# PEER value table: coefficients as the stationary operand, 512-wide rows as the moving one, results by token

### What does this kernel compute?

```python
def peer(h, wq, subkeys, u_tab, v_tab):
    ...                                   # experts, gates: (512 tokens, 128 picks)
        u = jnp.take(u_tab, eb, axis=0)
        vv = jnp.take(v_tab, eb, axis=0)
        act = jax.nn.gelu(jnp.einsum('tkd,td->tk', u, xb), approximate=False)
        return jnp.einsum('tk,tkd->td', gb * act, vv)
...
        x = x + peer(h2, peer_wq[l], peer_subkeys[l], peer_u[l], peer_v[l])
```

### Which lines change?

In the V stage the coefficients of 128 tokens become the stationary operand and 512 features of the V rows move: 6 results (3 token tiles, 2 halves), in 6 banks, of 3 passes each. The dense x is turned by token and added into these banks by 24 transposes through TensorE, and the own x by 8 more into banks 6 and 7, all after chunk 120; the 8 transposes of the own sums go. VectorE adds the own sums to the own x in one instruction and the own tokens are stored as soon as that is done. At the end ScalarE and VectorE each copy three banks, and 6 stores of 256 KB write the dense output by token.

```diff
@@ -2072,6 +2072,8 @@
 
 
     H, K, N = PH, TOPK, PK
+    HALF = D // 2
+    OWN_TOKENS = slice(0, P)
     RING, ROWS_AHEAD = 4, 5
     U0, V0 = 16, 16 + N
     CHUNKS = V0 + N
@@ -2164,10 +2166,19 @@
                 "hot_ready", "gated", "gates_mm", "gates_sb", "dots", "acted", "weighed", "adds", "summed", "coef_ready",
                 "coef_highs", "coef_lows", "out_ready", "stored"))
         indexed, spread_ready, looked_up = m.sem("pe_indexed"), m.sem("pe_spread_ready"), m.sem("pe_looked_up")
-        done_out = m.sem("pe_done_out")
+        done_out = [m.sem(f"pe_done_out{i}") for i in range(2)]
+        x_turned, own_out = m.sem("pe_x_turned"), m.sem("pe_own_out")
         gl_out, gl_in, gt_in, table_out = ([m.sem(f"pe_{x}{i}") for i in range(2)] for x in ("gl_out", "gl_in", "gt_in", "table_out"))
         row_in = [m.sem(f"pe_row{i}") for i in range(ROWS_AHEAD)]
         block = own.enter_context(nc.Block(no_gpsimd_drain=True))
+
+        def dense_tokens(t):
+            return slice((t + 1) * P, (t + 2) * P)
+
+        def y_dense(i):
+            return xT[:, i + 2, :]
+
+        y_own = xT[:, 0:2, :].rearrange("p a t -> p (a t)")
 
         def v_slab(n):
 
@@ -2190,10 +2201,12 @@
                     first = 4 * v_slab((g - V0) // 4) + g % 4
                     src = d.v_rows[first * P:(first + 1) * P, :]
                 sp.dma_start(raw[:, g % RING, :], src).then_inc(raw_in[g % RING], 16)
-            for k in range(DC):
-                sp.wait_ge(done_out, k + 1)
-                sp.dma_start(d.out[:, k, :], xT[:, k, :]).then_inc(stored, 16)
-            sp.wait_ge(stored, 16 * DC)
+            sp.wait_ge(own_out, 1)
+            sp.dma_start(d.out[OWN_TOKENS, :], y_own).then_inc(stored, 16)
+            for i in range(6):
+                sp.wait_ge(done_out[i % 2], i // 2 + 1)
+                sp.dma_start(d.out[dense_tokens(i // 2), i % 2 * HALF:(i % 2 + 1) * HALF], y_dense(i)).then_inc(stored, 16)
+            sp.wait_ge(stored, 16 * 7)
 
         @block.gpsimd
         def _(pool):
@@ -2299,20 +2312,24 @@
                 wait_low(pe, g)
                 if j == 0:
                     pe.wait_ge(coef_lows, n + 1)
-                for k in (3, 4, 5, 6, 7, 0, 1, 2) if v == 0 else range(DC):
-                    at = slice(k * P, (k + 1) * P)
-                    if v == 0 and k == 0:
+                for i in (3, 4, 5, 0, 1, 2) if v == 0 else range(6):
+                    t, half = i // 2, slice(i % 2 * HALF, (i % 2 + 1) * HALF)
+                    own = slice(t * P, (t + 1) * P)
+                    if v == 0 and i == 0:
                         pe.wait_ge(bank_free, V0)
-                    mm = three_passes(pe, m.bank[k][:, P:T], [high[:, slot, at], low[:, slot, at]],
-                                      [coef_high[n % 2][:, j, :], coef_low[n % 2][:, j, :]], v == 0, v == N - 1)
+                    mm = three_passes(pe, m.bank[i][:, :], [coef_high[n % 2][:, j, own], coef_low[n % 2][:, j, own]],
+                                      [high[:, slot, half], low[:, slot, half]], v == 0, v == N - 1)
                     if v == N - 1:
                         mm.then_inc(out_ready, 1)
                 if v < N - 1:
                     mm.then_inc(done, 1)
-                if v == N - 2:
-                    pe.wait_ge(summed, 1)
-                    for k in range(DC):
-                        pe.matmul(m.bank[k][:, 0:P], sums[:, 0, k * P:(k + 1) * P], m.ident, start=False, stop=False)
+                if v == N - 8:
+                    for t in range(TT):
+                        for k in range(DC):
+                            out = m.bank[6 + k // 4 if t == TT - 1 else 2 * t + k // 4][:, (k % 4) * P:(k % 4 + 1) * P]
+                            mm = pe.matmul(out, xT[:, k, OWN_TOKENS if t == TT - 1 else dense_tokens(t)], m.ident,
+                                           start=(t == TT - 1), stop=(t == TT - 1))
+                    mm.then_inc(x_turned, 1)
 
         @block.scalar
         def _(act):
@@ -2441,6 +2458,11 @@
                     if V0 + 4 * n + j + RING < CHUNKS:
                         split(V0 + 4 * n + j + RING)
 
+            act.wait_ge(x_turned, 1)
+            for i in range(0, 6, 2):
+                act.wait_ge(out_ready, i + 1)
+                act.activation(y_dense(i), m.bank[i][:, :], ACT.Copy).then_inc(done_out[0], 1)
+
         @block.vector
         def _(dve):
             chain = lambda instruction: m.chain(dve, instruction)
@@ -2634,12 +2656,15 @@
                     row += 1
                     if row == N:
                         dve.wait_ge(adds, N)
-                        dve.tensor_tensor(sums[:, 0, :], sums[:, 0, :], sums[:, 1, :], ALU.add).then_inc(summed, 1)
+                        chain(dve.tensor_tensor(sums[:, 0, :], sums[:, 0, :], sums[:, 1, :], ALU.add))
+                if v == N - 2:
+                    dve.wait_ge(x_turned, 1)
+                    dve.tensor_tensor(y_own, m.psum[:, 6:8, :].rearrange("p b n -> p (b n)"), sums[:, 0, :], ALU.add).then_inc(own_out, 1)
                 if v % 4 == 2 and v // 4 + 1 < N // 4:
                     coef_rest(v // 4 + 1)
-            for k in range(DC):
-                dve.wait_ge(out_ready, k + 1)
-                dve.tensor_tensor(xT[:, k, :], m.bank[k][:, :], xT[:, k, :], ALU.add).then_inc(done_out, 1)
+            for i in range(1, 6, 2):
+                dve.wait_ge(out_ready, i + 1)
+                dve.tensor_copy(y_dense(i), m.bank[i][:, :]).then_inc(done_out[1], 1)
 
 
 def over_high(m, act, raw, s, q):
@@ -3052,9 +3077,9 @@
     d.y_rows = scratch("y_rows", (2 * T, D))
     d.gelu = scratch("gelu_rows", (PK // 4, P, 4, DENSE))
     d.gates = scratch("gates_rows", (DENSE // GATE_TOKENS, P, PK, GATE_TOKENS))
-    out = nc.dram_tensor("y", (P, DC, T), F32, kind="ExternalOutput").ap()
+    out = nc.dram_tensor("y", (T, D), F32, kind="ExternalOutput").ap()
     d.out = out
     program(nc, d)
     result = run_bass_kernel_spmd(nc, [{"in_" + k: v for k, v in arrays.items()}], core_ids=[0])
     y = result.results[0]["y"]
-    return y.transpose(1, 0, 2).reshape(D, T).T.reshape(1, T, D)
+    return y.reshape(1, T, D)
```

### Where does the old version spend its time?

One profiled execution on the slowest core, in us unless ns is written; L12 is line 12 of the kernel. 1 busy time (PEld: TensorE's weight loads), 2 busy tenths in 40 slices (PEclk: granted clock), 3 DMA queues, 4 the chain that ended last, 5 costly groups with the idle time before them and its releaser, 6 DMA issues. The chain is left out here.

```text
span 2812.5 us, 36162 instructions
## 1 busy us (share of the span) xinstructions
PE 2704.3 (96%) x13985; PEld 2405.6 (86%) x13985; DVE 2089.0 (74%) x2835; ACT 1431.1 (51%) x1904; POOL 933.6 (33%) x493
## 2 busy tenths in 40 slices
PE   7999998996999999997988999999999999999999
PEld 4878886685888888876866899999999999999999
DVE  6376646557888899976665689788888778888884
ACT  4232124425777777775342344588788533333332
POOL 1425441231222222212122346533333434444520
PEclk9999999997999999998889999999999999999999
DMA  7336321116999999996211235689999999999993
GB/s 271 107 129 244 119 90 45 63 45 234 355 376 388 384 364 359 360 343 272 91 53 37 92 109 183 211 309 347 351 344 342 378 357 366 366 371 375 375 350 109
DMA packets 174433, 707.69 MB, mean 252 GB/s; under 512 B 24977, under 2 KB 52401, under 8 KB 140209
## 3 DMA queue, kind: packets, MB, share of 16 engines
q1 hardware_dynamic: 91008, 464.38, 45.3%
q0 software_dynamic: 47232, 142.66, 13.7%
q10 hardware_dynamic: 36016, 98.28, 9.3%
HBM read 661.70 MB, written 72.88 MB: 261 GB/s over the span
## 5 line engine op out<-in xcount | busy, mean ns | idle before, releaser
L135 PE MATMUL psum<-h_high,peer_high 128*128 128x384 f32 (+1 forms) x1664 | 570.1, 343 | 3.2 <-DVE h_low L2601 3.2
L137 PE MATMUL psum<-h_high,peer_low 128*128 128x384 f32 (+1 forms) x1664 | 564.4, 339 | 0.0
L136 PE MATMUL psum<-h_low,peer_high 128*128 128x384 f32 (+1 forms) x1664 | 564.3, 339 | 0.0
L2324 ACT ACTIVATE peer_high<-ring 128x1024 fp32r<-128x1024 f32 x268 | 283.1, 1056 | 324.7 <-PE psum L137 324.7
L2451 DVE TENSOR_TENSOR peer_low<-ring,peer_high 128x1024 fp32r<-128x1024 f32 x216 | 264.6, 1225 | 199.2 <-ACT peer_high L2324 188.6
L129 POOL TENSOR_TENSOR mx_slab_low<-mx_half_slab,mx_slab_high 128x1024 fp32r<-128x1024 f32 x85 | 214.7, 2528 | 396.8 <-ACT mx_slab_high L120 342.6
L1475 DVE TENSOR_TENSOR slab_low_moe<-half_slab_moe,slab_high_moe 128x2048 fp32r<-128x2048 f32 x126 | 285.6, 2287 | 52.1 <-ACT slab_high_moe L1417 52.0
L135 PEld LDWEIGHTS psum<-h_high,peer_high 128*128 128x128 f32 x1664 | 313.4, 188 | 9.5 <-issue 4.8
L136 PEld LDWEIGHTS psum<-h_low,peer_high 128*128 128x128 f32 x1664 | 313.5, 188 | 4.7
L137 PEld LDWEIGHTS psum<-h_high,peer_low 128*128 128x128 f32 x1664 | 313.0, 188 | 5.3
L2213 POOL DMA_INDIRECT pe_rows<-in_v_rows,pe_place x128 | 204.2, 1595 | 257.4 <-DVE pe_sums L2573 222.2
(11 more groups left out here) (487 smaller groups left out, 5988.4 us busy)
## 6 DMA issues: line engine op xcount, KB each, us to landing
half_slab_moe<-in_weights SPq DMA_DIRECT2D x128, 1024.0 KB, 7.4
ring<-in_weights SPq DMA_DIRECT2D x162, 512.0 KB, 4.8
hT<-in_weights SPq DMA_DIRECT2D x64, 1024.0 KB, 7.4
ring<-in_v_rows SPq DMA_DIRECT2D x128, 512.0 KB
mx_half_slab<-in_weights SPq DMA_DIRECT2D x44, 1024.0 KB, 5.0
gates_rows<-pe_table ACTq DMA_DIRECT2D x12, 2048.0 KB, 10.3
pe_gt<-gates_rows ACTq DMA_DIRECT2D x16, 1536.0 KB
gelu_rows<-pe_gl ACTq DMA_DIRECT2D x30, 768.0 KB
```

What stands on the lines that cost most here:

```text
L135: pe.matmul(out, w[0], x[0], start=start, stop=False)
L136: pe.matmul(out, w[0], x[1], start=False, stop=False)
L137: return pe.matmul(out, w[1], x[0], start=False, stop=stop)
L2324: act.activation(high[:, g % RING, :], raw[:, g % RING, :], ACT.Copy).then_inc(highs, 1)
```

### How long did it take before?

| what | value |
| --- | --- |
| profiled execution, its own time | 2814.26 us |
| its span | 2812.5 us |
| PE busy | 2704.3 us (96%), 13985 matmuls |
| PEld busy | 2405.6 us (86%) |
| DVE / ACT / POOL busy | 2089.0 (74%) / 1431.1 (51%) / 933.6 (33%) us |
| DMA | 707.69 MB, mean 252 GB/s |
| mean granted TensorE clock | 0.975 |

### What happened to the run time?

About level: a run takes 0.21% less time than it did.

The changed kernel takes 2805.14 us, the median of 22 runs (2802.97 to 2811.14), beside 2812.05 us for the kernel before, the median of 22 runs. The ratio is 0.9979, with a 95% interval of 0.9973 to 0.9985: some 7 us faster (4 to 8).

A forecast was written before the change was run, and what follows sets the result against it. The prediction took TensorE to bound the V stage before the change and DMA to limit it after while own rows are gathered. Its terms, -10 - 6 + 6 = -10 us, gave 2801 us, range 2783 to 2811.

The forecast's parts named there:

- TensorE bounds the V stage: V stage before the change: TensorE never stops, one 384-wide matmul every 0.1727 us, 531 us in all.
- Which leaves 0.214 us for a wide one: Price of a 512-wide matmul, taken from the query stage: 2304 x 0.214 = 494 us for the V stage, 37 us less.
- the narrow one waits for loads: V stage: 384-wide matmuls wait for weight loads, busy 100% of the time, while 512-wide ones stream.
- DMA becomes the limit at 378 to 386 GB/s: V stage while own rows are gathered: a chunk takes some 4.05 us, not 3.86; gain 0.095 x 106 = 10 us.
- the 2780 us that the prediction gave for this case: V stage: if DMA keeps up with the faster chunks, the full gain brings the kernel to 2780 us.
- late gathers of V rows might stall VectorE and bring 2818 us: V stage: with DMA full, VectorE makes low parts late, chunks take 4.2 us; strongest way to the other side.
- The transposes, 5.7 us back: V stage: transposes grow from 8 to 32, at 0.24 us each, which costs 5.7 us.
- The end, about a microsecond: End of the kernel: copies on two engines instead of adds on one, worth about a microsecond, not counted.
- which side of 0.2%: Whole kernel: faster by over 0.2% had chance 0.67, within 0.2% 0.24, slower 0.09.

### Why the time came near the forecast although its price and its limit were wrong

The main cause of the measured gain is the fixed part of each matmul's cost. It shows in the V stage, the last 530 us of the kernel, in which TensorE multiplies each chunk of 128 rows of the V table by the coefficients. Single matmuls there, start us first, are these: 384 columns (the kernel before, 39 matmuls from the first line to the last), 512 columns (the changed kernel, 33 matmuls) and 256 columns (the changed kernel with each wide matmul cut in two, 27 matmuls).

```profile
2794.97 0.33 PE L135 MATMUL psum<-h_high,peer_high 128*128 128x384 f32 x1
...
2801.73 0.34 PE L135 MATMUL psum<-h_high,peer_high 128*128 128x384 f32 x1
```

```profile
2793.69 0.39 PE L135 MATMUL psum<-peer_high,h_high 128*128 128x512 f32 x1
...
2801.17 0.39 PE L135 MATMUL psum<-peer_high,h_high 128*128 128x512 f32 x1
```

```profile
2600.04 0.28 PE L135 MATMUL psum<-peer_high,h_high 128*128 128x256 f32 x1
...
2603.28 0.28 PE L135 MATMUL psum<-peer_high,h_high 128*128 128x256 f32 x1
```

So matmuls of 256, 384 and 512 columns follow one another every 0.120, 0.1733 and 0.2267 us: 128 columns more cost 53.3 ns, which is 2.4 GHz (the granted clock is 1.00 in these stretches), and 13.3 ns stay at each width. What the 13.3 ns consist of is not shown: each of these matmuls has a weight load of its own, and no run took the loads away. Nor does the line reach down to the transposes, whose records of 128 columns came every 0.112 us (64 in 7.14 us) and not every 0.067.

Moving 512 in place of 384 moves the same 1,179,648 columns in 2304 matmuls in place of 3072, so it saves 768 x 13.3 ns = 10.2 us, and the traces show 10.2 us. The extra transposes (32 in place of 8) give 5.4 us back (with the 24 dense ones left out, the V stage was 5.4 us shorter and the kernel took 2800.32 us in place of 2805.14), and the end is 0.9 us shorter. That is 5.7 us; the medians differ by 6.9 us, with an interval of 4 to 8.

The Trainium skill ("TensorE: Matmul & The Clock Gate", section "Back-to-back issue gap") gives N/2.4 ns plus about 2.5 ns at the full clock as the gap of an isolated matmul of N columns, and about 131 ns at 512 columns for a sustained stream of loads and matmuls. The slope of the first agrees with the traces here; its fixed part does not, as it is 13.3 ns for these fp32 products that each bring their own weights, and neither does the 131 ns, as the stream here took 226.7 ns at 512 columns. The measurement decides.

Point by point:

- That TensorE bounds the V stage, with no wait for data: right, before and after, as TensorE's first matmul there is the last that waits for anything in either trace.
- "Which leaves 0.214 us for a wide one", so that the stage falls by 37 us: wrong; a wide one takes 0.2267 us and the stage fell by 10.2 us. The 0.214 came from a stretch of 20 us of the query stage of the kernel before, with 105 records, shared out as 24 wide to 8 narrow. Tiles there follow every 6.35 us, and that stretch held four groups of narrow records to three of wide ones. The start times in the same trace give it without any sharing out:

```profile
1606.63 1.05 PE L2237 MATMUL psum<-pe_subkeys,pe_q 128*128 128x128 f32 x8
...
1612.07 0.39 PE L137 MATMUL psum<-h_high,peer_low 128*128 128x512 f32 x1
1612.30 0.39 PE L135 MATMUL psum<-h_high,peer_high 128*128 128x512 f32 x1
1612.53 0.39 PE L136 MATMUL psum<-h_low,peer_high 128*128 128x512 f32 x1
1612.75 0.39 PE L137 MATMUL psum<-h_high,peer_low 128*128 128x512 f32 x1
```

  These are wide matmuls of that kernel, 0.227 us from start to start, as in the V stage after the change.
- That "the narrow one waits for loads": wrong. It was read from a weight-load share of 100%. With each wide matmul of the changed kernel cut into two of 256 columns, each with its own load, the share is also 100%, while matmuls and loads follow every 0.120 us; at one load for each 0.173 us that kernel would have taken about 3077 us, and it took 2834.64. The Trainium skill ("Perfetto Trace Analysis", section "Identifying the Most-Contended Engine") takes the weight-load share, beside the share of peak arithmetic, as a measure of how near TensorE is to its roofline; here shares of 83% and 100% both went with the same 13.3 ns.
- That DMA becomes the limit at 378 to 386 GB/s and holds a chunk at 4.05 us: wrong as a mechanism. Chunks do take 4.08 us with DMA at 378 to 382 GB/s and a share of 1.0, but TensorE sets that pace. With one of the 18 matmuls for a chunk left out, chunks came every 3.85 us at 398 to 403 GB/s, TensorE did not wait, and the kernel took 2776.09 us. With half of the V rows not loaded the pace of TensorE did not change at all, though DMA's share stayed at 1.03, so that run alone would not settle it. That DMA kept up did not bring the 2780 us that the prediction gave for this case, as the price of a matmul was wrong.
- That late gathers of V rows might stall VectorE and bring 2818 us: it did not happen. In the changed kernel the row sums waited for nothing, and at 403 GB/s they waited 3.4 us in all, without reaching TensorE.
- The transposes, 5.7 us back: right within a few tenths (5.4). The end, about a microsecond: right (0.9).

So the forecast of 10 us less stands near the measured 7 by luck, because two errors met: the matmul was priced 27 us too low for the stage, and a DMA limit that isn't there took some 20 of them away again (0.19 us on each of 106 chunks). The reason given for the gain, wide matmuls that stream where narrow ones wait for loads, and the reason given for its being cut short, DMA, were both wrong. The measured gain of 0.21% (0.15 to 0.27) also leaves open on which side of 0.2% it lies.

### What carries over to other kernels?

Price a matmul by start-to-start times of one shape, at two widths, and split it into columns and a fixed part; a wider move saves only the fixed part of the matmuls that it does away with. Before calling DMA the limit, look for an engine that waits for data: a busy share near 1.0 with no such wait is not a ceiling. A work term that a change adds beside the gain (here transposes) should be weighed against the fixed part alone, as it took back half.

### What did the runs show of the hardware?

DMA's busy share does not scale with what it moves: 323 GB/s came at 1.03 when half of the rows of each V chunk were loaded, 382 at 1.00 in the changed kernel, and 403 at 1.01 with one matmul of 18 left out. The Trainium skill ("Perfetto Trace Analysis", section "Identifying the Most-Contended Engine") advises judging DMA by how much of the memory bandwidth is used and calls its occupancy misleading; that the busy share misleads, these runs show. Weight loads are recorded as 188 to 192 ns at every width, although with 256 columns a new one starts every 120 ns. Where the true limit of DMA lies for this mix of transfers stays open: 403 GB/s is the most that a stretch of 100 us asked for.
